# Sums of squares of two norms in 32-column quarters of the array, in an eight-core decoder step, with new orders of work

## The chip, the cores and the metric

The program runs on the 8 cores of one Trainium2 chip. Every core runs the same instructions on its own share of the batch and never waits for another core. The time of a run is that of its slowest core, in microseconds (us) of device time. Each core has five engines that run side by side and wait for one another through counters: TensorE (PE, matmuls; PEld is its loading of weights), VectorE (DVE), ScalarE (ACT), GpSimd (POOL), which here only starts the transfers of weights, and SyncE (SP), which starts the other transfers.

## The reference

The program computes two layers of a decoder, for 2048 prompt tokens and 128 sampled tokens on each core. In each layer stand four norms: before the mixers (kind 1 in the code), after the mixers (kind 2), before the feed-forward part (kind 3) and after it (kind 4).

```
def rmsnorm(x, g):
    xf = x.astype(jnp.float32)
    y = xf * lax.rsqrt(jnp.mean(xf * xf, axis=-1, keepdims=True) + EPS)
    return (y * g.astype(jnp.float32)).astype(x.dtype)
...
    for l in range(DEPTH):
        h = rmsnorm(x, norm_mix_pre[l])
        (a_b, a_c, a_u, b_p, c_q, c_f, c_i, c_g, d_a, d_g) = jnp.split(h @ w_in[l], N_BLOCKS, axis=-1)
        ... four mixers: ya, yb, yc, yd
        mix = jnp.concatenate([ya, yb, yc, yd], axis=-1) @ w_out[l]
        x = x + rmsnorm(mix, norm_mix_post[l])
        h = rmsnorm(x, norm_ffn_pre[l])
        ff = (jax.nn.silu(h @ w_gate[l]) * (h @ w_up[l])) @ w_down[l]
        x = x + rmsnorm(ff, norm_ffn_post[l])
```

The mean runs over the 1024 model features.

## The kernel before

Activations lie transposed: features on the 128 partitions, in 8 tiles k, and tokens along the free dimension. A tile of tokens has 544 columns (512 of the prompt, 32 sampled), and every matmul over it is made in two halves of 272 columns. There are 4 such tiles and 2 layers, so 8 units of work, numbered g = 0 to 7.

**Stages.** The program is software-pipelined. Stage i (0 to 9) does the mixers of unit i together with the feed-forward part of unit i-1, and the last norm (kind 4) of unit i-2 with its residual sum. Stage 0 has no feed-forward part beside it, stage 8 has no mixers, stage 9 is the last norm alone. The functions `mixer_steps`, `ffn_steps` and `tail_steps` list the steps of each part in their fixed order. The table `PLACES` says, for each of PE, ACT and DVE and for each stage, how many mixer or tail steps come ahead of each feed-forward step (one digit in base 36 for each), and `schedule` merges the two lists by it. An engine then works strictly in that order and waits wherever an input or a buffer is missing. The order of the weight transfers on POOL follows the order on PE (`unit_order`), over 9 slots of weights.

**Names of steps.** `g` and `u` j are the gate and up projections of feed-forward tile j (16 matmuls each), `d` m a the down projection (22 matmuls for each half a). ACT turns `g` into TMPF (silu) and DVE multiplies it with `u` into ACTB. `bp`, `ac`, `au`, `ab`, `cf`, `cq`, `dg`, `da`, `gg`, `v` are projections from H for the mixers, `cv` is a convolution by matmuls with 32 columns of weights (UDX, DWX), `ca` and `cb` are attention chunks, `wo` is the output projection, `h` and `h3` make the normed inputs H and HF on DVE, `r2` and `r4` are the residual sums on DVE. `stats` of a kind is the norm's sum of squares on PE and the factor from it on ACT.

**A norm.** ACT writes the squares of 8 tiles, bf16, to SQM (SQF for kind 4). PE multiplies each with a matrix of ones (ONEB), 16 matmuls of 128 by 272 that accumulate, so that every partition holds the sum over all features. ACT makes the factor with two functions, Ln and then Exp (RSTM, or RSTF for kind 4). DVE applies it.

**PSUM.** The mixers have four banks (`pm`), the feed-forward part four others (`pf`). A step takes its banks only when the reader of what stood there has finished (`Banks.take`). All `g` steps share one pair of banks and all `u` steps the other pair.

**Rows of x.** When `r4` has finished tile k of unit i-2, SP loads tile k of unit i into XB and stores the result (`load_x`, `store_x`). ACT squares XB for the first norm of unit i (`sq`). On POOL the transfer of the weights of gate 10 waits until all 8 tiles of that x have landed.

Of the kernel before, what the change touches and what calls it, by code (L numbers as in the profile page):

```python
# [9 lines left out]
ALU = mybir.AluOpType  # L10
# [144 lines left out]

def mixer_steps(g):

    st = [("sq", g, q) for q in range(4)] + [("stats", g, 1)] + [("h", g, q) for q in range(4)]
# [9 lines left out]
    st += [("wo", g, m) for m in range(8)] + [("stats", g, 2)] + [("r2", g, k) for k in range(9)]  # L168
    st += [("stats", g, 3)] + [("h3", g, q) for q in range(4)]
# [12 lines left out]
def tail_steps(g):  # L182
    return [("stats", g, 4)] + [("r4", g, k) for k in range(8)]
# [6 lines left out]
        "90000a0050002360a0432221031203208a00000000005000000000000000",  # L190
        "0d0000000000000000050000a005000290a0432221031230208a00000050",
        "d000000000000000050000a005000290a0432221031203208a0000005000",
        "0d0000000000000000050000a006000290a0432221031230208a00000050",
        "d000000000000000050000a005000290a0432221031203208a0000005000",
        "0d0000000000000000050000a005000290a0432221031230208a00000050",
        "d000000000000000050000a005000290a0432221031203208a0000005000",
        "090000000000000000000000000000000000000000000000000000000000",
# [4 lines left out]
        "900000e010002090a0405040203020508020202010200600000000000000",  # L202
        "009000000000101010105000e0001000b0a0405040200802000a03030205",
        "9000000000101010105000e0001000b0a0405040203007000a0303020500",
        "009000000000101010105000f0001000b0a0405040200802000a03030205",
        "9000000000101010105000e0001000b0a0405040203007000a0303020500",
        "009000000000101010105000e0001000b0a0405040200802000a03030205",
        "9000000000101010105000e0001000b0a0405040203007000a0303020500",
        "009000000000000000000000000000000000000000000000000000000000",
# [4 lines left out]
        "06020803030601070c0404030202050b0002020102030000000000000000",  # L214
        "01020201020600000000020209030106080c040403020000000000000000",
        "030102020600000000020209030106080c04040302020000000000000000",
        "01020201020600000000020209030107080c040403020000000000000000",
        "030102020600000000020209030106080c04040302020000000000000000",
        "01020201020600000000020209030106080c040403020000000000000000",
        "030102020600000000020209030106080c04040302020000000000000000",  # L220
        "010202010201000000000000000000000000000000000000000000000000",
# [82 lines left out]
def ps_all(f):  # L304
    return halves(f)[:, :, 0:272]
# [14 lines left out]
def build_program():  # L320
# [35 lines left out]
    with ExitStack() as es:  # L356
        def sb(name, shape, dt):
            return es.enter_context(nc.sbuf_tensor(name, shape, dt))
# [21 lines left out]
        ONEB = sb("ONEB", [128, 128], BF16)  # L380
        EPSC = sb("EPSC", [128, 1], F32)
# [170 lines left out]
        def tensor(pe):  # L552
# [200 lines left out]
            steps = {"stats": stats, "ac": ac, "au": au, "ab": ab, "bp": bp, "dg": dg, "da": da, "bw": bw, "cv": cv, "cq": cq,  # L753
# [8 lines left out]
        def scalar(act):  # L762
# [5 lines left out]
            def stats(g, kind):  # L768
                R = RSTF if kind == 4 else RSTM
# [165 lines left out]
            steps = {"sq": sq, "stats": stats, "ac": ac, "bp": bp, "bw": bw, "dg": dg, "cv": cv, "zb": zb, "ln1": ln1, "ln2": ln2,  # L935
# [10 lines left out]
        def vector(dve):  # L946
            nt_user = [None, None]

# [6 lines left out]
            def dw(g):  # L955
                l = g // NTILE
                if l == 1:
                    dve.wait_ge(pe_done, ("Dc", 3, 1))
                dve.tt(DWX[:], CST[:, C_I4:C_I4 + 32].unsqueeze(1).broadcast_to([128, 64, 32]),
                       PAR[:, P_DX + 64 * l:P_DX + 64 * l + 64].unsqueeze(2).broadcast_to([128, 64, 32]), ALU.mult).then_inc(  # L960
                           dve_done, ("dw", l))

# [75 lines left out]
            def pb(g, c):  # L1038
                t, pp, ps_ = g % NTILE, PBp[:, c], PBs[:, c]
                iw = CST[:, C_IW + c:C_IW + c + 1]  # L1040
                if c == 1:
# [7 lines left out]
                    dve.tt(T2s[:, :, 15:23], T1s[:, :, 15:23], T1s[:, :, 7:15], ALU.add).then_inc(dve_done, ("t2s", g, c))  # L1049
                dve.wait_ge(dve_done, ("t2s", g, c))  # L1050
# [229 lines left out]
            def up(g, j):  # L1280
# [257 lines left out]
```

## Time and profile before

| | |
|---|---|
| median of 3 runs | 1689.64 us (1687.6 to 1891.82) |
| the profiled execution | 1688.21 us |
| its span, slowest core (core 1) | 1686.7 us |
| spans of the 8 cores | 1682.4 to 1686.7 us |
| mean granted clock of TensorE | 0.976 to 0.980 of full speed |
| PE busy | 1582.3 us (94%) |
| DVE, ACT, POOL busy | 838.8, 744.2, 516.9 us |

Busy time is the union of an engine's instructions. The profiled execution's own time lies 1.5 us above its span. The span contains stage 0, with PE waiting often, then seven stages of nearly 198 us each with both parts side by side, then a shorter stage 8 and the last norm.

### The profile page before, as it was taken

How to read it: one execution, taken by the hardware profiler on the slowest of the kernel's cores; microseconds unless marked ns; L12 is line 12 of the kernel's file. 1: busy time of each engine (PE TensorE's matmuls, PEld its weight loads, DVE VectorE, ACT ScalarE, POOL GpSimd, SP SyncE). 2: the span in 40 equal slices, each digit the busy share in tenths (PEclk: the TensorE clock that was granted, in tenths of full speed). 3: DMA queues.
4: the chain of work that ended last, by engine and by line, in shares of the span. 5: the costliest groups of instructions: out<-in, count | busy, mean ns of one | idle time of the engine just before them, and what ended most of it. 6: DMA issues, size and time to landing. Idle time of an engine off the chain costs nothing.

```text
span 1686.7 us, 37948 instructions; the slowest of 8 cores (1682.4 to 1686.7 us)
## 1 busy us (share of the span) xinstructions
PE 1582.3 (94%) x14064; PEld 1280.3 (76%) x14064; DVE 838.8 (50%) x1790; ACT 744.2 (44%) x1173; POOL 516.9 (31%) x966
## 2 busy tenths in 40 slices
PE   5756999999999999999999999999999999999995
PEld 3534877888878877888778888788877888788884
DVE  4745553435553565445653755535654455535212
ACT  2545356333555325543356435553255533564111
POOL 3401433323234333323423233122233422222220
PEclk9957999999999999999999999999999999999998
DMA  9923897876669867648956697676588975545542
GB/s 218 245 71 107 192 205 183 157 208 208 165 147 193 284 172 204 162 144 251 220 167 169 198 235 187 122 130 225 158 190 201 216 245 142 151 125 161 173 133 91
DMA packets 127060, 301.71 MB, mean 179 GB/s; under 512 B 23424, under 2 KB 36864, under 8 KB 126592
## 3 DMA queue, kind: packets, MB, share of 16 engines
q0 software_dynamic: 90688, 246.67, 59.2%
q1 hardware_dynamic: 36192, 52.60, 9.8%
q8 instruction: 117, 1.92, 0.5%
q14 instruction: 63, 0.52, 0.1%
HBM read 289.30 MB, written 70.97 MB: 214 GB/s over the span
## 4 chain that ended last, share of the span: by engine, by line
PE 83%; ACT 7%; DVE 5%; issue 3%; DMA 1%; SPq 1%; DVEq 0%; ACTq 0%
PE pf L95 53%; PE pm L95 30%; ACT L101 3%; SPq L131 1%; ACT RSTM L101 1%; DVE NTMP L112 1%; DMA XB<-xT 1%; ACT TMPF L101 1%; DVE H L112 1%; ACT MR L101 1%; ACT KTOK L101 1%; DVE FFR L104 1%; DVE MR L112 0%; ACT FFR L101 0%; DMA UDX<-FFR 0%
## 5 line engine op out<-in xcount | busy, mean ns | idle before, releaser
L95 PE MATMUL pf<-HF,WR 128*128 128x272 bf16 x5632 | 674.3, 280 | 7.6 <-ACT TMPF L101 6.9
L95 PEld LDWEIGHTS pf<-HF,WR 128*128 128x128 bf16 x5632 | 546.3, 98 | 116.8 <-issue 16.8
L131 POOL DMA_DIRECT2D WR<-wb x530 | 284.7, 539 | 750.4 <-PE pf L95 437.3
L95 PE MATMUL pf<-ACTB,WR 128*128 128x272 bf16 x2816 | 332.9, 279 | 0.0
L95 PEld LDWEIGHTS pf<-ACTB,WR 128*128 128x128 bf16 x2816 | 274.1, 98 | 51.7 <-issue 1.4
L95 PE MATMUL pm<-H,WR 128*128 128x272 bf16 x2240 | 275.1, 283 | 13.5 <-ACT FFR L101 3.9
L104 DVE TENSOR_TENSOR ACTB<-pf,TMPF 128x544 bf16<-128x544 f32 x176 | 127.4, 724 | 293.1 <-PE pf L95 222.2
L95 PEld LDWEIGHTS pm<-H,WR 128*128 128x128 bf16 x2240 | 218.0, 98 | 66.4 <-issue 25.0
L101 ACT ACTIVATE TMPF<-pf 128x544 f32<-128x544 f32 x176 | 109.6, 623 | 305.3 <-PE pf L95 283.3
L101 ACT ACT_TABLE_LOAD x116 | 148.8, 1283 | 66.4 <-PE pm L95 38.1
L101 ACT ACTIVATE MR<-pm 128x544 f32<-128x544 f32 (+4 forms) x184 | 94.6, 524 | 180.2 <-PE pm L95 180.0
L95 PE MATMUL pm<-MIX,WR 128*128 128x272 bf16 x1024 | 122.2, 282 | 2.5 <-ACT MR L101 1.8
L112 DVE SCALAR_TENSOR_TENSOR NTMP<-MR,PAR,RSTM 128x544 f32<-128x544 f32 x64 | 49.9, 780 | 140.3 <-ACT RSTM L101 140.3
L95 PEld LDWEIGHTS pm<-MIX,WR 128*128 128x128 bf16 x1024 | 100.2, 98 | 23.5 <-issue 4.4
L131 POOL DMA_DIRECT2D wb<-WR x174 | 96.6, 555 | 64.6 <-DMA WR<-w_in_u 35.5
L101 ACT ACTIVATE FFR<-pf 128x544 f32<-128x544 f32 x64 | 39.8, 622 | 136.1 <-PE pf L95 136.1
L101 ACT ACTIVATE SQM<-XB 128x544 bf16<-128x544 f32 x128 | 79.8, 652 | 36.1 <-DVE XB L104 24.8
L95 PE MATMUL pm<-SQM,ONEB 128*128 128x272 bf16 x448 | 66.0, 295 | 29.0 <-ACT SQM L101 28.4
L131 POOL DMA_DIRECT2D WR<-w_down_u x96 | 51.0, 535 | 130.3 <-PE pf L95 65.1
L95 PEld LDWEIGHTS pm<-SQM,ONEB 128*128 128x128 bf16 x448 | 42.6, 99 | 46.8 <-issue 39.3
L112 DVE SCALAR_TENSOR_TENSOR NTMP<-FFR,PAR,RSTF 128x544 f32<-128x544 f32 x64 | 49.8, 779 | 49.4 <-ACT RSTF L101 49.4
L112 DVE SCALAR_TENSOR_TENSOR HF<-XB,PAR,RSTM 128x544 bf16<-128x544 f32 x64 | 45.2, 781 | 51.2 <-ACT RSTM L101 51.2
(124 smaller groups left out, 1281.7 us busy)
## 6 DMA issues: line engine op xcount, KB each, us to landing
WR<-wb POOLq DMA_DIRECT2D x498, 256.0 KB, 3.8
wb<-WR POOLq DMA_DIRECT2D x158, 256.0 KB, 6.6
WR<-w_down_u POOLq DMA_DIRECT2D x64, 256.0 KB, 5.8
WR<-w_gate_u POOLq DMA_DIRECT2D x43, 256.0 KB, 6.0
WR<-w_up_u POOLq DMA_DIRECT2D x43, 256.0 KB, 6.3
WR<-w_in_u POOLq DMA_DIRECT2D x40, 256.0 KB, 9.2
XB<-xT SPq DMA_DIRECT2D x32, 272.0 KB, 9.7
x<-FFR SPq DMA_DIRECT2D x32, 272.0 KB, 9.1
```

What stands on the lines that cost most here:

```text
L95: return Ins(self.h and self.h.matmul(out, lhsT=lhsT, rhs=rhs, start=start, stop=stop))
L101: return Ins(self.h and self.h.activation(out=out, in_=in_, func=func, **kw))
L104: return Ins(self.h and self.h.tensor_tensor(out=out, in0=in0, in1=in1, op=op))
L112: return Ins(self.h and self.h.scalar_tensor_tensor(out=out, in0=in0, scalar=scalar, in1=in1, op0=op0, op1=op1))
L131: return Ins(self.h and self.h.dma_start(out=out, in_=in_))
```

## The change

Two of the four norms get their sum of squares in another way: kind 4 for all 8 units, and kind 1 for all units but the first. That is 15 norms. Instead of 16 matmuls with all 128 columns of ones, PE makes 16 matmuls with 32 columns of ones. Tile 4q+b goes to quarter b of the array, so that four tiles are summed on 32 partitions each (step `stats`, group `part`). DVE then copies the partial sums from PSUM as bf16 (PSUMH) and writes what the rounding left as a second bf16 tile (PSUML). A new step `sum` multiplies both with a matrix of 1/32 (PARTB), 4 matmuls, which gives the whole sum on every partition. ACT makes its factor after `sum`. The matmuls of `stats` now begin when all 8 squares are there, where each pair waited for its own square before.

The three tables of places are new in every stage. One wait in the pooling mixer now names a later event (the key `t4s`).

```
+def in_groups(g, kind):
+    return (g > 0 and kind == 1) or kind == 4
+def norm_steps(g, kind):
+    return [("stats", g, kind)] + ([("sum", g, kind)] if in_groups(g, kind) else [])
...
 PLACES = {
     "PE": (
         "",
-        "90000a0050002360a0432221031203208a00000000005000000000000000",
-        "0d0000000000000000050000a005000290a0432221031230208a00000050",
...
+        "513080230300233217603323220014011066020000100010000000200159",
+        "0101600001100000302102061322120280b042032210224020a000324500",
...
             def stats(g, kind):
-                f = mbank.take(pe, ("nst", kind, g), 2 if kind in (3, 4) else 0, 2, act_done, ("ln", kind, g))
...
+                f = mbank.take(pe, ("part", kind, g), bank, 2, dve_done, ("low", kind, g))
                 for k in range(8):
                     pe.wait_ge(act_done, ("sq", kind, g, k))
-                    mm = two_halves(f, ONEB[:], src[:, k], k, 8)
-                mm.then_inc(pe_done, ("nst", kind, g))
+                for q in range(2):
+                    for a in range(2):
+                        for b in range(4):
+                            mm = pe.matmul(f[32 * b:32 * b + 32, a * 512:a * 512 + 272], ONEB[:, 0:32],
+                                           src[:, 4 * q + b, a * 272:(a + 1) * 272], q == 0, q == 1)
+                mm.then_inc(pe_done, ("part", kind, g))
+
+            def sum_parts(g, kind):
+                f = mbank.take(pe, ("nst", kind, g), 2 if kind in (3, 4) else 0, 2, act_done, ("ln", kind, g))
+                pe.wait_ge(dve_done, ("high", kind, g))
+                two_halves(f, PARTB[:], PSUMH[:], 0, 2)
+                pe.wait_ge(dve_done, ("low", kind, g))
+                two_halves(f, PARTB[:], PSUML[:], 1, 2).then_inc(pe_done, ("nst", kind, g))
...
+            def low(g, kind):
...
+                dve.copy(halves(PSUMH[:]), f).then_inc(dve_done, ("high", kind, g))
+                dve.wait_ge(dve_done, ("high", kind, g))
+                dve.tt(halves(PSUML[:]), f, halves(PSUMH[:]), ALU.subtract).then_inc(dve_done, ("low", kind, g))
```

**First place: PE at the start of stage 5**, which stands for stages 3, 5 and 7. Rows with pf and HF are `g` and `u` steps of 16 matmuls, SQF is the norm of kind 4, SQM the norm of kind 1. Before:

```order
329 L95 MATMUL pf<-ACTB,WR 128x272 x44
330 L95 MATMUL pm<-SQF,ONEB 128x272 x16
331 L95 MATMUL pf<-HF,WR 128x272 x272
332 L95 MATMUL pm<-SQM,ONEB 128x272 x16
333 L95 MATMUL pf<-HF,WR 128x272 x80
334 L95 MATMUL pm<-H,WR 128x272 x96
```

And after the change:

```order
375 L95 MATMUL pf<-HF,WR 128x272 x16
376 L95 MATMUL pm<-SQF,ONEB 32x272 x16
377 L95 MATMUL pf<-HF,WR 128x272 x16
378 L95 MATMUL pm<-PSUMH,PARTB 128x272 x2
379 L95 MATMUL pm<-PSUML,PARTB 128x272 x2
380 L95 MATMUL pf<-HF,WR 128x272 x224
381 L95 MATMUL pm<-SQM,ONEB 32x272 x16
382 L95 MATMUL pf<-HF,WR 128x272 x16
383 L95 MATMUL pm<-PSUMH,PARTB 128x272 x2
384 L95 MATMUL pm<-PSUML,PARTB 128x272 x2
385 L95 MATMUL pf<-HF,WR 128x272 x80
386 L95 MATMUL pm<-H,WR 128x272 x64
```

The norm of kind 4 stood ahead of all feed-forward steps; now its first part comes after `g` 0 and its `sum` after `u` 0. The norm of kind 1 came after 17 feed-forward steps and now comes after 16.

**Second place: ACT at the start of stage 5.** TMPF is the silu of a `g` step, RSTM the norm of kind 3 of the stage before, RSTF the norm of kind 4, SQM<-XB the squares for kind 1. Before:

```order
514 L101 ACTIVATE RSTM<-pm,EPSC 128x544
515 L101 ACTIVATE RSTM<-RSTM 128x544
516 L101 ACTIVATE FFR<-pf 128x544
517 L101 ACTIVATE SQF<-pf 128x544
518 L101 ACTIVATE RSTF<-pm,EPSC 128x544
519 L101 ACTIVATE RSTF<-RSTF 128x544
520 L101 ACTIVATE TMPF0<-pf 128x544
```

And after the change:

```order
506 L101 ACTIVATE RSTM<-pm,EPSC 128x544
507 L101 ACTIVATE RSTM<-RSTM 128x544
...
512 L101 ACTIVATE TMPF0<-pf 128x544
513 L101 ACTIVATE RSTF<-pm,EPSC 128x544
514 L101 ACTIVATE RSTF<-RSTF 128x544
515 L101 ACTIVATE TMPF1<-pf 128x544
516 L101 ACTIVATE TMPF0<-pf 128x544
```

Before, the Ln and Exp of the two norms followed each other with only copies and squares between them; now the silu of `g` 0 stands between them.

**Third place: PE in the middle of stage 5**, from `cf` 0 to `cq` 1. Rows with pm and H are mixer projections. Before:

```order
338 L95 MATMUL pf<-HF,WR 128x272 x64
339 L95 MATMUL pm<-H,WR 128x272 x16
340 L95 MATMUL pm<-MR,PWB 128x272 x2
341 L95 MATMUL pf<-HF,WR 128x272 x16
342 L95 MATMUL pm<-H,WR 128x272 x96
343 L95 MATMUL pf<-HF,WR 128x272 x32
344 L95 MATMUL pm<-H,WR 128x272 x16
345 L95 MATMUL pm<-WR,H 128x256 x32
```

And after the change:

```order
394 L95 MATMUL pm<-H,WR 128x272 x16
395 L95 MATMUL pm<-MR,PWB 128x272 x2
396 L95 MATMUL pf<-HF,WR 128x272 x16
397 L95 MATMUL pm<-H,WR 128x272 x64
398 L95 MATMUL pf<-HF,WR 128x272 x32
399 L95 MATMUL pm<-H,WR 128x272 x48
400 L95 MATMUL pm<-WR,H 128x256 x32
```

The first run of six projections was `cf` 1, `dg` 0, `da` 0, `dg` 1, `da` 1, `cq` 0. Now `g` 15 and `u` 15 come ahead of `da` 1, and `cq` 0 follows `da` 1 later. In stages 2, 4 and 6 `g` 16 and `u` 16 come between `da` 1 and `cq` 0.

## Rows read from the trace of the kernel before

**Rows 1.** The page, busy time, share of the span and instructions of each engine.

```profile
PE 1582.3 (94%) x14064; PEld 1280.3 (76%) x14064; DVE 838.8 (50%) x1790; ACT 744.2 (44%) x1173; POOL 516.9 (31%) x966
```

**Rows 2.** Timeline of PE, start of stage 5: start, length, what, [idle before].

```profile
948.30 2.02 PE L95 MATMUL pm<-SQF,ONEB 128*128 128x272 bf16 x16
950.15 3.87 PE L95 MATMUL pf<-HF,WR 128*128 128x272 bf16 x32
954.46 27.96 PE L95 MATMUL pf<-HF,WR 128*128 128x272 bf16 x240 [0.43 <-ACT TMPF L101]
982.25 2.02 PE L95 MATMUL pm<-SQM,ONEB 128*128 128x272 bf16 x16
...
990.28 3.87 PE L95 MATMUL pf<-HF,WR 128*128 128x272 bf16 x32 [0.46 <-ACT TMPF L101]
```

**Rows 3.** Timeline of PE, one convolution step of stage 5.

```profile
1056.17 2.02 PE L95 MATMUL pf<-HF,WR 128*128 128x272 bf16 x16
1058.12 1.91 PE L95 MATMUL pm<-UDX,DWX 128*32 128x512 bf16 x32
1059.96 0.29 PE L98 MATMUL pm<-IDOB,MR 128*128 128x128 bf16 x2
```

**Rows 4.** Timeline of PE, window 1058.10 to 1058.14 alone.

```profile
1058.12 0.40 PE L95 MATMUL pm<-UDX,DWX 128*32 128x512 bf16 x4
```

**Rows 5.** Weight loads by form, 785 to 983 us: count, busy, mean ns.

```profile
L95 PEld LDWEIGHTS pm<-UDX,DWX 128*32 128x32 bf16 x64 | 1.6, 96 | 1.9 <-issue 0.7
```

**Rows 6.** The page's costliest groups: count, busy, mean ns, idle before.

```profile
L104 DVE TENSOR_TENSOR ACTB<-pf,TMPF 128x544 bf16<-128x544 f32 x176 | 127.4, 724 | 293.1 <-PE pf L95 222.2
```

**Rows 7.** Timeline of ACT, the norm of kind 1 in stage 5.

```profile
984.35 1.28 ACT L101 ACT_TABLE_LOAD   x1 [0.94 <-PE pm L95]
...
986.45 0.66 ACT L101 ACTIVATE RSTM<-RSTM 128x544 f32<-128x544 f32 x1
988.11 1.28 ACT L101 ACT_TABLE_LOAD   x1 [1.00 <-DVE H L112]
989.41 0.62 ACT L101 ACTIVATE TMPF<-pf 128x544 f32<-128x544 f32 x1
```

**Rows 8.** Timeline of PE, middle of stage 5.

```profile
1005.11 5.72 PE L95 MATMUL pf<-HF,WR 128*128 128x272 bf16 x48
1010.97 3.87 PE L95 MATMUL pm<-H,WR 128*128 128x272 bf16 x32
...
1014.90 7.58 PE L95 MATMUL pf<-HF,WR 128*128 128x272 bf16 x64
1022.62 2.02 PE L95 MATMUL pm<-H,WR 128*128 128x272 bf16 x16
...
1026.89 9.43 PE L95 MATMUL pm<-H,WR 128*128 128x272 bf16 x80 [0.17 <-issue]
1036.77 2.02 PE L95 MATMUL pm<-H,WR 128*128 128x272 bf16 x16 [0.46 <-ACT FFR L101]
```

**Rows 9.** SP's loads of x in stage 5: duration, first and last start.

```profile
L131 SPq DMA_DIRECT2D XB<-x x8: 319/320/383, 953.7 to 968.3; - x8
...
DMA to landing us min/median/max: 3.7/7.5/14.5
```

**Rows 10.** The same in stage 6, which began at 1146.1.

```profile
L131 SPq DMA_DIRECT2D XB<-x x8: 319/320/538, 1154.7 to 1169.8; - x8
...
DMA to landing us min/median/max: 4.7/8.0/9.2
```

**Rows 11.** Windows of stage 5: busy time (instructions) of each engine, PEclk, DMA share, GB/s.

```profile
969.00:977.00 8.00, 8.00 (x71) 6.76 (x70) 1.45 (x2) 3.88 (x7) 1.07 (x2) 1.00 1.02 298
```

**Rows 12.** Timelines of ACT, then PE, in stage 1.

```profile
153.74 4.47 ACT L101 ACTIVATE SQM<-XB 128x544 bf16<-128x544 f32 x8
...
163.41 5.72 PE L95 MATMUL pf<-HF,WR 128*128 128x272 bf16 x48 [0.73 <-ACT TMPF L101]
...
267.11 0.39 PE L95 MATMUL pm<-MR,IDOB 128*128 128x272 bf16 x2 [0.60 <-ACT MR L101]
```

More of the change, by code:

```diff
@@ L153, in of @@
         return self.where[group]
+def in_groups(g, kind):
+    return (g > 0 and kind == 1) or kind == 4
+def norm_steps(g, kind):
+    return [("stats", g, kind)] + ([("sum", g, kind)] if in_groups(g, kind) else [])
 def mixer_steps(g):
-    st = [("sq", g, q) for q in range(4)] + [("stats", g, 1)] + [("h", g, q) for q in range(4)]
+    st = [("sq", g, q) for q in range(4)] + norm_steps(g, 1) + [("h", g, q) for q in range(4)]
     dw = [("dw", g)] if g % NTILE == 0 else []
@@ L167, in mixer_steps @@
            ("hq", g), ("hn", g), ("hm", g)]
-    st += [("wo", g, m) for m in range(8)] + [("stats", g, 2)] + [("r2", g, k) for k in range(9)]
-    st += [("stats", g, 3)] + [("h3", g, q) for q in range(4)]
+    st += [("wo", g, m) for m in range(8)] + norm_steps(g, 2) + [("r2", g, k) for k in range(9)]
+    st += norm_steps(g, 3) + [("h3", g, q) for q in range(4)]
     return st
@@ L182, in tail_steps @@
 def tail_steps(g):
-    return [("stats", g, 4)] + [("r4", g, k) for k in range(8)]
+    return norm_steps(g, 4) + [("r4", g, k) for k in range(8)]
 PLACES = {
@@ L380, in build_program @@
         ONEB = sb("ONEB", [128, 128], BF16)
+        PARTB = sb("PARTB", [128, 128], BF16)
+        PSUMH = sb("PSUMH", [128, W], BF16)
+        PSUML = sb("PSUML", [128, W], BF16)
         EPSC = sb("EPSC", [128, 1], F32)
@@ L558, in stats @@
             def stats(g, kind):
-                f = mbank.take(pe, ("nst", kind, g), 2 if kind in (3, 4) else 0, 2, act_done, ("ln", kind, g))
                 src = SQF if kind == 4 else SQM
+                bank = 2 if kind in (3, 4) else 0
+                if not in_groups(g, kind):
+                    f = mbank.take(pe, ("nst", kind, g), bank, 2, act_done, ("ln", kind, g))
+                    for k in range(8):
+                        pe.wait_ge(act_done, ("sq", kind, g, k))
+                        mm = two_halves(f, ONEB[:], src[:, k], k, 8)
+                    mm.then_inc(pe_done, ("nst", kind, g))
+                    return
+                f = mbank.take(pe, ("part", kind, g), bank, 2, dve_done, ("low", kind, g))
                 for k in range(8):
                     pe.wait_ge(act_done, ("sq", kind, g, k))
-                    mm = two_halves(f, ONEB[:], src[:, k], k, 8)
-                mm.then_inc(pe_done, ("nst", kind, g))
+                for q in range(2):
[10 more added lines that the diff above has]
+                two_halves(f, PARTB[:], PSUML[:], 1, 2).then_inc(pe_done, ("nst", kind, g))
             def proj(g, name, group, bank, reader, key, banks=mbank):
@@ L768, in stats, with norm @@
             def stats(g, kind):
+                if not in_groups(g, kind):
+                    norm(g, kind)
+            def norm(g, kind):
                 R = RSTF if kind == 4 else RSTM
@@ L933, in down @@
                 act.act(halves(SQF[:, m]), f, AF.Square).then_inc(act_done, ("sq", 4, g, m))
-            steps = {"sq": sq, "stats": stats, "ac": ac, "bp": bp, "bw": bw, "dg": dg, "cv": cv, "zb": zb, "ln1": ln1, "ln2": ln2,
+            steps = {"sq": sq, "stats": stats, "sum": norm, "ac": ac, "bp": bp, "bw": bw, "dg": dg, "cv": cv, "zb": zb, "ln1": ln1, "ln2": ln2,
                      "ln4": ln4, "cq": cq, "cf": cf, "p1b": p1b, "p1c": p1c, "p1d": p1d, "gg": gg, "v": v, "ca": ca, "cb": cb,
@@ L961, in dw @@
                            dve_done, ("dw", l))
+            def low(g, kind):
+                if not in_groups(g, kind):
+                    return
+                f = ps_all(mbank.of(("part", kind, g)))
+                dve.wait_ge(pe_done, ("part", kind, g))
+                if last_parts:
+                    dve.wait_ge(pe_done, ("nst",) + last_parts[-1])
+                last_parts.append((kind, g))
+                dve.copy(halves(PSUMH[:]), f).then_inc(dve_done, ("high", kind, g))
+                dve.wait_ge(dve_done, ("high", kind, g))
+                dve.tt(halves(PSUML[:]), f, halves(PSUMH[:]), ALU.subtract).then_inc(dve_done, ("low", kind, g))
             def h(g, q):
```

54 lines of the change are left out of this document (28 added, 26 removed).

## The prediction

> **What bounds the kernel now.** I read the page first: PE is busy for 94% of the span, DVE and ACT for half of it or less [rows 1]. So a microsecond counts only if PE's row of work gets shorter or PE waits less. Next I read the timeline of PE through one stage, stage 5, which has 197.8 us, from 948.3 [rows 2] to 1146.1, where stage 6 begins [rows 10]. The reader should see two things in it. First, 16 matmuls of 272 columns take 1.85 us (948.30 to 950.15), 0.116 each, with nothing between them; the lengths printed, 2.02, hold the modelled end of the last one. Second, what PE loses is a handful of short waits, and each is found by taking 0.116 per matmul from one row to the next: 0.60 before 954.46, 0.62 before 990.28 [rows 2], 0.30 before 1010.97, 0.30 before 1022.62, 0.61 before 1036.77 [rows 8]. PE never waits for weights in that stretch. Third, I read ACT's timeline for what a norm costs after PE: its load of function tables starts only after PE is done, and from PE's last matmul (984.10) to the end of the Exp (987.11) pass 3.0 us. The next silu loads its table again, and only once its own `g` has ended at 987.81, so the pair of banks is free 2.5 us after `g`, while `u` covers 1.85 of them [rows 7]. That is the 0.62.
>
> **The price of one norm.** Before: 1.85. After: 4 passes of quarters, 4 matmuls of `sum`, and two changes of the array's shape.
> The convolution step has the same shape, 32 columns of weights. Four of its matmuls start within 0.04 us [rows 4], and its 32 matmuls of 512 columns take 1.84 us (1058.12 to 1059.96) [rows 3]; 8 passes at 0.116 x 512/272 = 0.218 are 1.75, so four quarters cost one pass, and 0.09 is left for the change of shape. On the way in it is 0.10 (1056.17 to 1058.12 less 1.85). Loading 32 columns of weights takes 96 ns [rows 5], less than the 116 of a pass.
> So the new norm is 0.46 + 0.46 + 0.19 = 1.12, and saves 0.74. Bounds: 0.93 if the changes of shape are free, and a loss of 0.66 if each quarter is a pass of its own.
> By the Trainium skill (TensorEngine Tiling (Array Packing), Key Properties) changing the tiling mode drains the array. The trace shows less: a full drain would have held the convolution until 1058.19, where the last `g` matmul ends, and it started at 1058.12. With a full drain at all 26 changes the sum would be 26 x 0.07 = 1.8 us higher. The page TensorE: Matmul & The Clock Gate of the Trainium skill (Measured speedup vs the span model) has four tiles 3.07 times as fast, not 4; with that ratio a pass is 0.151 and the sum another 1.8 higher, while the 1.84 us above speak for the full 4.
>
> The saving counts only where PE is not waiting for the squares: in 12 norms of stages 2 to 7 and one of stage 8. DVE gets two operations for each, at most 0.72 each as the product that reads PSUM [rows 6] (an operation with one PSUM input; the copy is no longer than that and hardly under half of it). DVE has the time, and `sum` stands 1.85 us after the quarters, about as long as 0.3 to hand over and 2 x 0.72 take.
>
> **Odd stages (3, 5, 7).** (a) Two norms: -1.48. (b) The start of the stage. Let X be the end of `sum`, which now comes 1.85 (`g` 0) + 0.65 + 1.85 (`u` 0) + 0.46 = 4.8 after the stage begins. ACT must load the table for the Ln anew, since a silu now stands between this norm and the last. Its Exp ends at X + 3.0, the silu of `g` 1 then needs 1.28 + 0.62, and `g` 2 can start at X + 5.2; PE is there at X + 3.7. Wait 1.5 where 0.60 was: +0.9. (c) The waits before `au` 1 and `cf` 0, both on DVE's products for bank release, go, because DVE finishes these ahead of the next feed-forward product: -0.6. (d) `cq` 0 waited for ACT to empty the bank of `dg` 1 [rows 8]; two feed-forward steps now stand between: -0.6. (e) Rows of x. The residual sums follow X, so loads of x run until 23.8 us into the stage, not 20.0 [rows 9]. Stage 6 did just that (last at 1169.8, 23.7 in) and each row landed within 9.2 [rows 10]. With 8.6 the last lands at 32.4, its square is ready at 33.4, and the quarters now need all squares before they start. PE is there at 16 x 1.85 + 1.12 + 1.5 = 32.3: +1.1. Bounds: no wait if it lands in 7.5, the median [rows 9], and 7.0 if it takes 14.5. Sum -0.7, three times: **-2.0**.
>
> **Even stages (2, 4, 6).** Norms -1.48, `cf` 0 -0.3, `cq` 0 -0.6. `cb` 3 and `cb` 4 now stand side by side and share a bank, with ACT's copy between: +0.4, as for the 0.61 of (d) without the 0.2 for changes of shape that go. The quarters for kind 1 come 35.1 in; x lands at about 33. Sum -2.0, three times: **-5.9**. The 0.6 after each norm's silu stays in all stages, as `g`, `u`, `g` still follow each other there.
>
> **Stage 8**, one norm: -0.7. **Stage 1.** The squares for the norm of kind 1 end at 158.2 [rows 12] whatever PE does, so nothing is saved. The quarters start after them, then DVE's two operations and `sum` follow `g` 0, and the silu of `g` 0 comes after the norm on ACT. PE's clock was granted in full only from about 158; now PE idles until then, so `g` 0 may run at the lower of its two levels. `g` 1 then starts at 165.6 to 167.3 instead of 163.41, and PE has one `g` less behind it when the mixers begin: +2.2 to +3.9, I take +3.0. `cq` 0 and the head norm (0.60 before 267.11) lose their waits: -1.2. Sum **+1.8**. **The last norm** has no cover: quarters 0.46, less the 0.2 of the pair it replaces, DVE 1.5, and two hand-overs of 0.3, all ahead of ACT's last table load: **+2.4**. Other short waits (the head norm later by a down step): an allowance of -0.3 in six stages, **-1.8**.
>
> **The sum** is -2.0 - 5.9 - 0.7 + 1.8 + 2.4 - 1.8 = -6.2 us. The profiled execution took 1688.2 (span 1686.7), 1.4 under the median shown. So **1682**.
>
> **Rivals.**
> *Late rows of x, slower than before.* In the window from 969 to 977 the DMA engines have no room left (share 1.02) [rows 11], and in stage 5 a row took 14.5 us [rows 9]. If the later loads meet that in stages 3, 5 and 7, each waits 7.0 instead of 1.1: 3 x 5.9 = 17.7, **1700**. It decides from 10.7 us to land, 2.1 more than I take, where the three stages eat the gain. Against it: stage 6 with the same late start stayed under 9.2. Chance 0.12.
> *Quarters one after another*, so that the change doesn't do what it says: 13 x 1.40 = 18.2 more, **1700**. Against it stand rows 3 and 4. 0.04.
> *The new orders cost nothing where I see new waits* (b, e and the start of stage 1): -3 x 2.0 - 3.0, **1673**. For it: the order of ACT and DVE may leave slack that a reading by hand misses. 0.20.
> *They also clear most of the 0.6 waits on silu* and the remaining copies: about 1.5 more in each of six stages, **1664**. Against it: the `g`, `u`, `g` after each norm. 0.07.
> My forecast, 1676 to 1689, has 0.55; 0.02 is left for what I don't see.
>
> **Numbers.** The range that leaves out 2 in 10 goes from the middle between the last two cases, 1668, to 1692, where rows of x come partly late. A measurement of this kernel tells about 2% from no change, here 33.8 us. A gain of that size needs three times the saving of all 13 norms; a loss needs late x in all stages and serial quarters as well. So 0.02 faster, 0.95 within, 0.03 slower.
>
> **What the changed profile would show.** Each quarter group of 16 takes 0.5 to 0.65 on PE, each `sum` 0.46. Stages 3, 5, 7 last 197.1, stages 2, 4, 6 about 195.8. In odd stages PE waits 1.5 before `g` 2, for ACT's TMPF, and about 1 before the quarters of SQM, for ACT. No wait stands before `cq` 0. Stage 1 ends no earlier than before, and the last table load starts 2.4 later after the last `d` step. The prediction fails if rows of x take over 11 us, if quarters cost a pass each, or if the even stages don't shrink by 2.

## The result and the profile after

The changed kernel took 1707.1 us (median of 4 runs) against 1689.6: 1.0101 of the kernel before, 95% interval 1.0081 to 1.0121. It is 1% slower where 0.4% faster was forecast, and 15 us above the upper end of the range. The profiled execution took 1706.9 us (span 1705.4), 18.7 more than that of before. Of each kernel some executions ran with half of the cores or all at a lower clock and took some per cent longer (1891.8 before, 1971.6 after); every ratio here, and every time of an experiment, leaves them out.

The head of the page (what it is made of, as in [rows 1]) and two of its groups and the head of its chain of waits:

```profile
span 1705.4 us, 38152 instructions; the slowest of 8 cores (1689.6 to 1705.4 us)
PE 1578.0 (93%) x14124; PEld 1272.9 (75%) x14124; DVE 859.7 (50%) x1821; ACT 749.7 (44%) x1179; POOL 516.4 (30%) x966
PE 76%; DVE 7%; DMA 6%; ACT 6%; issue 3%; SPq 1%; DVEq 0%; ACTq 0%; POOL 0%; POOLq 0%
L95 PE MATMUL pf<-HF,WR 128*128 128x272 bf16 x5632 | 686.2, 280 | 15.9 <-ACT TMPF L101 15.3
L95 PE MATMUL pm<-SQM,ONEB 128*128 128x272 bf16 (+1 forms) x448 | 55.5, 304 | 38.4 <-ACT SQM L101 37.1
```

and the same two groups of the kernel before, with the chain's head:

```profile
PE 83%; ACT 7%; DVE 5%; issue 3%; DMA 1%; SPq 1%; DVEq 0%; ACTq 0%
L95 PE MATMUL pf<-HF,WR 128*128 128x272 bf16 x5632 | 674.3, 280 | 7.6 <-ACT TMPF L101 6.9
L95 PE MATMUL pm<-SQM,ONEB 128*128 128x272 bf16 x448 | 66.0, 295 | 29.0 <-ACT SQM L101 28.4
```

The same 5632 feed-forward matmuls are busy 11.9 us longer and wait 8.3 longer, for silus; the sums of squares (SQM) are busy 10.5 less, as they should (7 norms at 2.02 less 0.65 are 9.6), and wait 9.4 longer, for squares. DMA has come into the chain with 6%, where it had 1%. And the cores have moved apart: 1689.6 to 1705.4, before 1682.4 to 1686.7. The slowest core sets the time.

Stage 7 on the slowest core shows how a wait arises. PE's timeline of its start (columns as in [rows 2]; the stage begins at 1355.56):

```profile
1357.51 0.65 PE L95 MATMUL pm<-SQF,ONEB 128*32 128x272 bf16 x16
1358.09 2.03 PE L95 MATMUL pf<-HF,WR 128*128 128x272 bf16 x16
1359.97 0.39 PE L95 MATMUL pm<-PSUMH,PARTB 128*128 128x272 bf16 x2
1360.20 0.39 PE L95 MATMUL pm<-PSUML,PARTB 128*128 128x272 bf16 x2
1360.43 3.87 PE L95 MATMUL pf<-HF,WR 128*128 128x272 bf16 x32
1365.63 14.99 PE L95 MATMUL pf<-HF,WR 128*128 128x272 bf16 x128 [1.32 <-ACT TMPF L101]
1383.32 9.24 PE L95 MATMUL pf<-HF,WR 128*128 128x272 bf16 x64 [2.71 <-ACT TMPF L101]
1392.49 0.65 PE L95 MATMUL pm<-SQM,ONEB 128*32 128x272 bf16 x16
```

Four quarters at once, as forecast: from 1357.51 to 1358.09 pass 0.58, which is 0.46 and a change of shape. The wait of 1.5 before `g` 2 is there (1365.63 less 1360.43 and 3.71 is 1.49). What I had not seen in advance is the row at 1383.32: PE waits 2.9 us (2.71 idle) before `g` 6 for a silu, and then 64 matmuls take 9.17 us where 7.42 is due. ScalarE's timeline there, and below it the time that the eight rows of x of this stage took from issue to landing, show why:

```profile
1375.20 0.62 ACT L101 ACTIVATE TMPF<-pf 128x544 f32<-128x544 f32 x1 [3.08 <-PE pf L95]
1375.73 1.74 ACT L101 ACTIVATE SQM<-XB 128x544 bf16<-128x544 f32 x3
1381.89 0.66 ACT L101 ACTIVATE SQM<-XB 128x544 bf16<-128x544 f32 x1 [4.43 <-DMA XB<-x]
1382.46 0.61 ACT L101 ACTIVATE TMPF<-pf 128x544 f32<-128x544 f32 x1
```

```profile
DMA to landing us min/median/max: 4.7/9.5/10.6
```

ScalarE does its work in order. The squares of rows 0 to 3 of x stand ahead of the silu of `g` 5; row 3, issued as the fourth of eight, landed 26.3 us into the stage; the silu, ready since 1378.6, waited behind its square until 1382.46, and PE behind the silu. The Trainium skill (TensorE: Matmul & The Clock Gate, Architectural detail: the array is 16× 32×32, not 1× 128×128) has ScalarE's queue strictly first in, first out; by that rule a silu cannot pass a square, and the trace agrees.

The 1.75 us on top are the clock. Two windows of that stretch (columns as in [rows 11]):

```profile
1378.00:1380.00 2.00, 2.00 (x20) 1.68 (x19) 1.58 (x3) 0.00 (x0) 0.81 (x2) 1.00 0.99 299
1384.00:1386.00 2.00, 2.00 (x12) 1.37 (x10) 0.00 (x0) 0.00 (x0) 0.00 (x0) 0.53 1.02 401
```

PE was granted the full 2.4 GHz before the wait; behind it the mean over 2 us is 0.53, so nearly all of them ran at the level of 1.2.

In stages 2 to 4 the wait stands before the quarters themselves, and in stages 2 and 3 the lower clock follows it too. Stage 2:

```profile
394.35 1.10 PE L95 MATMUL pm<-SQM,ONEB 128*32 128x272 bf16 x16 [2.32 <-ACT SQM L101]
395.38 3.13 PE L95 MATMUL pf<-HF,WR 128*128 128x272 bf16 x16
398.35 0.40 PE L95 MATMUL pm<-PSUMH,PARTB 128*128 128x272 bf16 x2
```

From 394.35 to 398.35 pass 4.0 us, where the same steps take 2.6 without a wait ahead of them (387.81 to 390.39 in e1, below).

### The profile page after: what moved, and what is told of

The parts are those of the page before. It is cut to its first block, busy times and chain, and to the rows that moved or that the text cites. A ratio compares the mean times of both kernels' runs of the same rounds, so it can differ in the third digit from the quotient of the medians.

```text
span 1705.4 us, 38152 instructions; the slowest of 8 cores (1689.6 to 1705.4 us)
## 1 busy us (share of the span) xinstructions
PE 1578.0 (93%) x14124; PEld 1272.9 (75%) x14124; DVE 859.7 (50%) x1821; ACT 749.7 (44%) x1179; POOL 516.4 (30%) x966
## 4 chain that ended last, share of the span: by engine, by line
PE 76%; DVE 7%; DMA 6%; ACT 6%; issue 3%; SPq 1%; DVEq 0%; ACTq 0%; POOL 0%; POOLq 0%
PE pf L95 48%; PE pm L95 28%; ACT L101 2%; DMA XB<-x 2%; DMA XB<-xT 2%; DVE FFR L104 2%; DVE NTMP L112 2%; DMA WR<-w_in_u 2%; SPq L131 1%; DMA wb<-WR 1%; DVE ACTB L104 1%; ACT TMPF L101 1%; ACT RSTM L101 1%; ACT KTOK L101 1%; ACT FFR L101 0%
## 5 line engine op out<-in xcount | busy, mean ns | idle before, releaser
L95 PE MATMUL pf<-HF,WR 128*128 128x272 bf16 x5632 | 686.2, 280 | 15.9 <-ACT TMPF L101 15.3
L95 PE MATMUL pm<-SQM,ONEB 128*128 128x272 bf16 (+1 forms) x448 | 55.5, 304 | 38.4 <-ACT SQM L101 37.1
L95 PEld LDWEIGHTS pm<-SQM,ONEB 128*128 128x128 bf16 (+1 forms) x448 | 34.9, 101 | 53.9 <-issue 48.0
## 6 DMA issues: line engine op xcount, KB each, us to landing
x<-FFR SPq DMA_DIRECT2D x32, 272.0 KB, 10.5
```

The lines of the kernel that those rows point to most:

```text
L95: return Ins(self.h and self.h.matmul(out, lhsT=lhsT, rhs=rhs, start=start, stop=stop))
```

## The experiments

Each group of experiments ran beside the kernel before, which lay between 1687.9 and 1691.3 us; the ratios are to it. Three theories for the 25 us between 1682 and 1707. **Late rows**: squares wait for rows of x, on ScalarE ahead of silus. **New small waits**: at the end of the attention and elsewhere in the new orders. **Quarters**: their chain over VectorE and back costs more than it saves.

### e1: the squares of other rows

```
- act.wait_ge(x_in[g % 2][k], ("x", g));  square of XB[g % 2][:, k]
+ act.wait_ge(dve_done, ("x2", g - 1, 7)); square of XB[(g + 1) % 2][:, k]
```

For units 2 to 7 this norm's squares no longer wait for the rows of x and no longer read them: the kernel leaves out their true sum, and its results are wrong by that.

> The changed kernel, but ScalarE's squares for the norm of kind 1 read the rows of the tile before (long in SBUF) in place of the rows of x that are being loaded; so this norm's sums are of other numbers, and nothing else differs. Late rows of x (my theory of the miss): the waits that the squares put before `g` 6, before the quarters and before `sum` 1 go. On the slowest core they held 16 us in six stages, on the quickest 6; so 1690 to 1696 us against 1707, cores within 6 us of each other where they are 16 us apart now, and stages 3, 5, 7 at 198.5 to 199. Rival, the new orders' own small waits (at the end of the attention, at the seam) are all of the loss: 1704 to 1707, nothing moves.

1694.2 us, 1.002 of the kernel before (0.9998 to 1.0042): its distance to that kernel falls from 17.1 us to 3.4, so 13.7 come back. Stages 3, 5, 7 last 198.1 on every core (core 1 of the changed kernel: 202.1, 201.9, 202.6), the cores are within 8.3 us. PE's start of stage 7 has one wait left, that before `g` 2:

```profile
1349.16 22.40 PE L95 MATMUL pf<-HF,WR 128*128 128x272 bf16 x192 [1.32 <-ACT TMPF L101]
1371.50 0.65 PE L95 MATMUL pm<-SQM,ONEB 128*32 128x272 bf16 x16
```

So late rows cost the slowest core 13.7 us: shown. On core 1 stages 2 to 7 are 16.8 us longer in the changed kernel than in e1. The forecast had 3.3 of these, so 13.5 of the 25 us between forecast and result are late rows, and 11 to 12 are something else. One wait stays in e1: on core 7 PE waits 2.5 us before `g` 10 of stage 4, for its weights.

### e2 and e6: the stores behind the loads, in the changed kernel and in the one before

```
  for k in range(8):
      wait x4 of row k; load_x(i, k)
-     store_x(i - 2, k)
+ for k in range(8):
+     store_x(i - 2, k)
```

> The changed kernel, but on SP's queue all eight loads of rows of x of a stage are issued first and the eight stores of the finished tile only behind them (now load and store alternate). Late rows of x, because loads wait behind stores of 278 KB each: the last row lands 5 to 6 us after its issue in place of 9 to 12, at about 29 to 30 us of the stage; PE's waits before the quarters go; 1692 to 1697 us. Rival, the rows are late because the weights' transfers fill the DMA engines whatever the stores do: the last row lands within 1 us of where it did, 1705 to 1707. Second rival: the stores now come too late for their reader (`ac` 0 on ScalarE at some 45 us of the stage waits for them): a new wait before `au` 0 or `ab` 0 of over 1 us in each stage, 1700 to 1712.

1696.1, 1.0023 (0.9998 to 1.0048). In stage 7 of core 1 the rows now land like this:

```profile
DMA to landing us min/median/max: 2.8/5.3/6.4
```

The last row of a stage lands at 29.4 to 31.4 us into it, not at 33.5 to 36.7, and no wait for a square is left. 13 us come back, with the true rows squared. But on two cores a wait of 2.1 and 2.7 us stands before `g` 10 of stage 2, and on one of them 2.0 in stage 5, for the weights: POOL issues them behind the last row of x, and now they meet all the stores.

By the Trainium skill (DMA: Bandwidth & Descriptors, Queues, rings and completion order) each DMA engine takes the queues it has work for in turn, packet by packet. So what stands ahead in SP's own queue delays a row of x, and the stores' place in it decides between x and weights; the medians of 9.5 us with a store ahead of each load and 5.3 without agree.

> The kernel before, with the stores of a stage issued behind its eight loads. Its TensorE had no wait for x that I could see (the last row landed at 31 to 34 us of the stage, the norm read it at 35.7 to 39.4): the rows land 3 to 5 us earlier and the time stays, 1687 to 1693 us against 1692. Rival, late rows already cost the kernel before some 0.5 us per stage and core: 1684 to 1688, with the cores' spans closer together.

1687.8 against 1687.9 (ratio 1.0, 0.9991 to 1.001). The kernel before had no wait for x to lose; the new orders made it.

### e3 and e4: new orders with full norms, old orders with quarters

e3 keeps every place and does 16 matmuls of 128 columns where the quarters stood; e4 sets `stats`, one `g` or `u`, and `sum` where the old norm stood.

> The new orders with the old arithmetic: at the place of the quarters the full 16 matmuls of 128 columns, no copies on VectorE, no matmuls at the place of `sum`, ScalarE's Ln at the place of `sum`. The quarters are worth what their rows say (0.74 us of TensorE each, 13 effective norms, less where their chain of copies makes a wait): 1712 to 1717 us against 1707. Rival, the quarters and their chain over VectorE and back are themselves what cost the time: this runs faster than the changed kernel, 1695 to 1703.

> The old orders with the new arithmetic: quarters where the full norm stood, the two sums one matmul group of the feed-forward later, the copies on VectorE ahead of the ACTB product of that group, ScalarE's Ln behind the silu of a `g` that lies between. If the new orders are what costs: 1680 to 1690 us, below or at the kernel before (1689.6); rows of x are issued some 2.5 us later than before in stages 3, 5, 7 (7.5 us in place of 5.4). Rival, the quarters' own chain costs more than the 9.6 us that they save: 1695 to 1705.

e3: 1698.5, 1.0045 (1.0028 to 1.0063). e4: 1707.5 (two executions, no interval) against 1691.3. Both rivals seemed right: quarters cost 9 and 16 us. The traces say where. PE at the start of stage 5 in e4:

```profile
956.68 0.65 PE L95 MATMUL pm<-SQF,ONEB 128*32 128x272 bf16 x16 [1.38 <-ACT SQF L101]
959.65 5.75 PE L95 MATMUL pf<-HF,WR 128*128 128x272 bf16 x48
966.25 2.01 PE L95 MATMUL pf<-HF,WR 128*128 128x272 bf16 x16 [0.84 <-ACT TMPF L101]
969.71 22.40 PE L95 MATMUL pf<-HF,WR 128*128 128x272 bf16 x192 [1.45 <-DVE ACTB L104]
```

A full norm reads its eight squares one after the other and starts 1.6 us before it needs the last. Quarters wait for all eight (1.38 here, right behind `d` 7.1). And `sum` at the end of a pair (`u`, `sum`, `g`) puts the Ln between two silus that PE needs soon. In even stages 0.6 becomes 1.5, twice; in odd ones the wait behind the norm of kind 4 becomes 1.0 and 1.6 (the last two rows), that behind kind 1 becomes 1.5. Each of these eats the 0.74. In e3 the wait before `g` 2 of stages 3, 5, 7 is 0.56 again, and late squares cost core 1 some 11 us, not 17. So this is a matter of places; what quarters are worth in a good place is left to e15.

### e5: the end of the attention, on TensorE alone

```
stages 3, 5, 7
- g 21, ca 4, cb 3, u 21, cb 4, d 0.0
+ g 21, ca 4, u 21, cb 3, d 0.0, cb 4
stages 2, 4, 6
- cb 3, cb 4, d 1.0, d 1.1, hn
+ cb 3, d 1.0, cb 4, d 1.1, hn
```

> The kernel of e2 (stores behind the loads), and in TensorE's order `cb` 3 and `cb` 4 are set apart again: in stages 3, 5, 7 `u` 21 stands between `ca` 4 and `cb` 3 and `d` 0.0 between `cb` 3 and `cb` 4 (on VectorE ACTB 21 ahead of the steps of `cb` 3), in stages 2, 4, 6 `d` 1.0 between `cb` 3 and `cb` 4. If the adjacent steps are what costs (1.67 us before `cb` 3 in odd stages, 1.02 before `cb` 4 in even ones, against 0.1 to 0.2 of switches that come instead): 1.45 us less in three stages and 0.8 in three: 6.8 in all, 1689 to 1691 us against 1696.9. Rival, the wait only moves to `hn`, which now stands one step behind `cb` 4 in place of two (the squares of O come late): 0.7 or more ahead of `hn` in even stages, 1693 to 1697.

1700.5, 1.0071 (1.0057 to 1.0085): slower than e2, whose ratio was 1.0023. The rival, and more. PE's timeline in stage 4 of core 3, and the window of the 22 matmuls from 902.86 (columns as in [rows 11]):

```profile
897.15 2.71 PE L95 MATMUL pf<-ACTB,WR 128*128 128x272 bf16 x22
901.19 0.39 PE L95 MATMUL pm<-MR,IDOB 128*128 128x272 bf16 x2 [1.33 <-ACT MR L101]
902.86 6.93 PE L95 MATMUL pf<-ACTB,WR 128*128 128x272 bf16 x44 [0.73 <-ACT SQF L101]
```

```profile
902.86:907.06 4.20, 4.20 (x22) 2.88 (x23) 1.18 (x2) 4.19 (x7) 0.23 (x1) 0.59 0.85 114
```

`hn` waits 1.5 us for ScalarE's squares of O, which start only after `cb` 4; the next 22 matmuls wait again and then run at 0.59 of the clock, 4.2 us for 2.55. In odd stages `cb` 3 got rid of its wait and 1.1 us stood before `d` 0.0, for the silu of `g` 21 that stood behind `ca` 4 on ScalarE. The experiment didn't test what it should: a step moved on one engine moves the wait.

### e7 and e8: a first candidate

Stages 3, 5, 7 in the changed kernel's order of stage 6; stores behind loads as in e2; e5's edit for even stages in all; full norms in stage 1 (old order) and for the last one. e8 is e7 with full norms.

> A kernel put together from what the traces showed: stores behind loads; stages 3, 5, 7 in the order of stage 6 (the sum of kind 4 between `g` 1 and `u` 1, wait 0.62 where the changed kernel's odd stages have 1.48); `cb` 4 one step behind `cb` 3; the norm of stage 1 and the last of all with full columns, stage 1 in the old order. Six stages at 195.8 to 196.5 us against 197.9 before (13 us less), stages 0 and 1 as before, the tail as before: 1675 to 1680 us against 1692. Rival, the odd stages need their own place (the slots of the weights come round otherwise) and the later rows of x block there: stages 3, 5, 7 at 198 or more, 1683 to 1690.

> The kernel of e7 with the old arithmetic in every norm: 16 matmuls of 128 columns at the quarters' place, no copies, no matmuls at the place of `sum`, Ln and Exp still at that place. Quarters worth 0.74 us where the sum has a good place: 12 of them, 8 to 9 us slower than e7. Rival, the quarters' chain gives it all back wherever it stands: within 2 us of e7.

e7: 1694.9, 1.0039 (1.0024 to 1.0054). e8: 1708.4 (two executions), 1.0116 (1.0096 to 1.0136). The expectation of e7, 1675 to 1680, failed. Stages 6 and 7 of e7 last 198.0 and 198.1, alike, so the odd stages don't need a place of their own; 1.5 us of that is e5's mistake (1.5 and 1.2 of waits against 1.0 and 0.2), made in six stages. e8's distance of 13.5 holds 1.66 of slow clock behind that same wait, in most stages of seven cores, so it is no price of a norm. The waits for the weights of `g` 10 are there too. PE in stage 5 of core 0, and the DMA issues around it (number, size, median us to landing):

```profile
993.71 2.01 PE L95 MATMUL pf<-HF,WR 128*128 128x272 bf16 x16 [1.63 <-DMA WR<-w_gate_u]
996.99 2.01 PE L95 MATMUL pf<-HF,WR 128*128 128x272 bf16 x16 [1.26 <-DMA WR<-w_up_u]
```

```profile
x<-FFR SPq DMA_DIRECT2D x8, 272.0 KB, 10.5
WR<-w_gate_u POOLq DMA_DIRECT2D x3, 256.0 KB, 10.3
```

### e9 to e12: a second candidate

e9 takes the end of the attention from the old even stages on all three engines at once, and issues the stores once PE is done with `g` 8. e10 is e9 with full norms, e11 is e9 with the changed kernel's end of the attention, e12 is e9 with loads and stores alternating.

```
+ sp.wait_ge(pe_done, ("used", (i - 1, "gate", 8)))
  for k in range(8):
      store_x(i - 2, k)
```

> The kernel of e7 with two things changed. The end of the attention (from `u` 18 on TensorE, `g` 19 on ScalarE, `u` 19 on VectorE) is taken over from the old even stages on all three engines at once, since e5 and e7 showed that a step moved on TensorE alone only moves the wait (1.49 us ahead of `hn`, 1.20 in it, in place of 1.02). And the eight stores of a stage are issued only when TensorE has done with `g` 8, because in e7 the weights of `g` 10 to `g` 11, issued at 31.5 us behind the last row of x, waited behind eight stores and landed at 41.8 where TensorE wanted them at 40. If both readings hold: stages 2 to 7 at 195.5 us (stage 6 of the changed kernel is 196.5, less 1.0), no wait ahead of `g` 10: 1674 to 1678 us against 1688 to 1692. Rival, the late stores now collide with the transfers behind them (the weights of the projections, the spread of `ud`), or `ac` 0 on ScalarE waits for them: 1 us or more in each stage, 1681 to 1688.

> The kernel of e9 with full-column norms at the same places (no copies, no matmuls at `sum`). Now no row of x is late and no wait stands behind: the quarters by themselves. By their rows 12 times 0.74: 8 to 9 us slower than e9. Rival, a full norm takes its squares one by one and starts before the last is there, and its Ln needs no chain over VectorE: it gains that back where it stands, within 3 us of e9.

> The kernel of e9 with the end of the attention as the changed kernel's even stages have it (`cb` 4 right behind `cb` 3). If that adjacency costs 1.02 us and its neighbours 0.1: 1.0 in each of six stages, 6 us slower than e9. Rival, the wait is hidden behind a later one anyway: within 1.5 us of e9.

> The kernel of e9 with the changed kernel's issue of loads and stores, one store behind each load. Late rows of x as in the changed kernel, but in six stages of the even kind: the last row at 33 to 36 us against 35.2 for the quarters of the norm of kind 1; by the changed kernel's even stages on its slow cores (3.6, 0.5 and 0 us) 1 to 2 us per stage: 6 to 12 us slower than e9. Rival, with all stages of the even kind rows are in time: within 2 us of e9.

Against 1690.0: e9 1704.1 (1.0068, 1.004 to 1.0096), e10 1707.2 (1.0099, three executions), e11 1699.6 (1.0045), e12 1687.3 (0.9982, 0.9968 to 0.9996). The rival of e9 named the cause, though its 1681 to 1688 was far too low: `ac` 0 on ScalarE waits until the stores have left FFR, the silu of `g` 11 stands behind it, and PE waits 7.2 us before `g` 12 in stage 3 of core 4. That drowns the comparisons with e10 and e11, except in stages 6 and 7, where no store is late. There e9 has 196.6 and 196.5, e10 197.7 and 197.8. e11 has 196.5 and 196.4: no worse. The old end of the attention saved 1.0, and the old end of the stage, which came with it, took 0.97 back at the start of the next. I put that down to the squares of `d` 7.1 on ScalarE when I wrote e13; the trace shows another wait. Stage 7 of core 0 in e9:

```profile
1335.13 1.60 PE L95 MATMUL pf<-HF,WR 128*128 128x272 bf16 x12
1337.04 0.39 PE L95 MATMUL pf<-HF,WR 128*128 128x272 bf16 x2 [0.30 <-DVE HF L112]
1337.73 0.39 PE L95 MATMUL pf<-HF,WR 128*128 128x272 bf16 x2 [0.30 <-DVE HF L112]
1338.05 0.65 PE L95 MATMUL pm<-SQF,ONEB 128*32 128x272 bf16 x16
```

In the old end only 44 matmuls, not 66, stand between the norm of kind 3 and `g` 0, so VectorE still makes the last two tiles of HF when `g` 0 reads them: 0.47 us each, and none before the quarters. In stage 2, which has no such end ahead of it, e9 lasts 195.4 to 195.6 on all cores, as expected. e12 was to be 6 to 12 us slower than e9 and is 17 faster: it has none of e9's waits for stores.

### e13 to e15: the third candidate

From the first `wo` of a stage on the changed kernel's even order stands again. e13 alternates loads and stores; in e14 each store is three rows behind its load; e15 is e14 with full norms.

```
  load_x(i, k)
- store_x(i - 2, k)
+ if k >= 3:
+     store_x(i - 2, k - 3)
```

> The kernel of e12 (loads and stores alternating), but from the first `wo` of a stage on in the changed kernel's even order again: the old end of the stage had left the squares of `d` 7.1 to ScalarE's last place and with it a wait of 1.07 us before the four quarters in stages 3 to 7. If that is all: five stages 1.07 us shorter, 1681 to 1684 us against 1687.9 for e12. Rival, the stages shorter by 1 us meet later rows of x (issued 0.9 us earlier, but so is their reader): 1686 or more.

> The kernel of e13 with each store three rows behind its load (the last three stores behind the last load). Between e2 (all stores behind: rows at 30 us, but weights of `g` 10 late by up to 3 us) and alternating (rows at 34 to 36, weights in time). If both waits come from one full set of DMA engines, the last row lands at 32 to 33.5 us, `g` 10 waits at most 0.5: 1678 to 1681 us, 2 to 3 less than e13, cores closer together. Rival, what rows gain weights lose: same as e13 within 1 us.

> The kernel of e14 with full-column norms at the same places. In the undisturbed stages 6 and 7 of e10 against e9 a stage with two full norms was 1.0 and 1.3 us longer (I had taken 1.48). Quarters worth that: 6 stages and stage 8 at 1.15 and 0.7: 7 to 9 us slower than e14. Rival, as in e3 against the changed kernel, full norms bear late squares better and gain it back: within 3 us of e14 or faster.

Against 1690.2: **e13 1679.9** (0.9948, 0.9914 to 0.9982), **e14 1677.8** (0.9936, 0.9907 to 0.9965), e15 1683.8 (0.9967, 0.9941 to 0.9992). e14 beats both kernels, by 0.6 and 1.6%. Its head:

```profile
span 1675.8 us, 38148 instructions; the slowest of 8 cores (1667.6 to 1675.8 us)
PE 1571.5 (94%) x14116; PEld 1267.7 (76%) x14116; DVE 856.7 (51%) x1817; ACT 749.3 (45%) x1179; POOL 515.9 (31%) x966
```

Stages 3 and 7 last 195.5 to 195.7 on all cores, before 197.8 to 199.3. On three cores that I read the last row of x lands at 32.3 to 34.4 us in stages 3 and 5, and `g` 10 and `u` 10 together wait up to 0.8 for weights. Stage 5 still loses 2.4 and 2.9 on cores 4 and 7: 0.8 before the quarters, 1.3 and 2.0 before `g` 10 for its weights; stage 2 loses 1.6 on one. Between e13 and e14 lie 2 us, within both intervals, so that the stores' place is worth this is not shown. e13 and e14 came out a little below what was expected. e15's stages 3 and 7 last 196.8: two full norms cost 1.3 more than two of quarters, 0.65 each where I had taken 0.74. With rows in time and `sum` between `g` and `u`, quarters pay. The two intervals overlap slightly, while the stages, alike on all cores, show it; the 6 us of the whole time fit, below the 7 to 9 expected.

### e16: the changed kernel with the old end of the attention

```
stages 3, 5, 7, TensorE
- u 17, g 18, ca 1, u 18, cv 1, g 19, cb 0, u 19, ca 2, cb 1, g 20, ln 1, u 20,
-   ca 3, cb 2, g 21, ca 4, cb 3, u 21, cb 4, d 0.0, d 0.1, hn
+ u 17, ca 1, cv 1, g 18, cb 0, u 18, ca 2, cb 1, g 19, ln 1, u 19, g 20,
+   ca 3, cb 2, u 20, ca 4, g 21, cb 3, u 21, d 0.0, cb 4, d 0.1, hn
```

> The changed kernel, with the end of the attention (from `u` 17 or 18 to the first `wo`) as in the kernel before on all three engines, and nothing else. This is the term that my prediction had left at 0.4 us in even stages and nothing in odd ones. By the gaps of the two kernels: 4.8 less 3.5 us in odd stages, 4.1 less 3.0 in even ones, 6.9 us in all: 1699 to 1701 against 1707. Rival, the wait only moves (as in e5) : 1705 or more.

1700.1 against 1690.2, 1.0057 (1.0027 to 1.0087). But five of its ten executions lie at 1695.0 to 1697.4 and five at 1702.8 to 1710.7, so this median is a time that none of them had, and that it falls into the expected 1699 to 1701 is luck; I go by stages. Stage 6 lasts 195.6 to 195.7 on seven cores, 0.9 less than in the changed kernel. Stage 7 of core 7 lasts 197.2 with 0.5 of waits for squares in it; without them 196.7, 1.4 less than the 198.1 of e1. The waits are gone and none has come: 3 x 1.4 + 3 x 0.9 = 6.9, as expected. The stages show it; the whole time doesn't settle it. The lower five lie 11 us below the changed kernel, which ran on another chip, 4 more than these waits, and what the 4 are stays open.

## Why the prediction was wrong

**It failed at term (e), rows of x, and at the rival built on it.** I took 8.6 us to land and 32.4 for the last row; it landed at 33.5 to 35.0 in odd stages, 9 to 11 us after its issue. Worse, I looked at the last row alone, against the quarters. The new order of ScalarE puts the squares of rows 0 to 3 ahead of the silu of `g` 5, so a row in the middle, landing at 25 to 27, holds PE. And in the even stages I wrote that no wait would come: 2.5 us before the quarters in stage 2 on core 1. On that core I had 3.3 us of waits for x in three stages, and there were 16.8, +13.5: 7.3 of waits before the quarters in stages 2 to 5, 4.7 before `g` 6 in stages 5 and 7, and 4.7 of lower clock behind the waits of 2.5, 2.6 and 2.9 in stages 2, 3 and 7, a term that the sum put at nothing. (e1 takes away the forecast's 3.3 too and gave 13.7 from slowest core to slowest core.) The rival had the cause and the sign, and gave it too small a chance with 0.12. That its 1700 lies near is partly luck: it had one row of 14.5 us and a wait of 7.0 before the quarters of each odd stage, and here rows took 9 to 12, no wait was above 2.9 on that core, and stage 2, the silu and the clock did the rest. The row that should have counted was the 14.5 of [rows 9] with the share of 1.02 of [rows 11], not the quiet 9.2 of stage 6 [rows 10].

**Cores.** I read one core. In the kernel before all cores had room and agreed to 4.3 us. Once that is used up, each loses when its own transfers are late, and the slowest counts: 1705.4 and 1689.6 for the same program in one execution.

**The end of the attention was not in the sum for odd stages.** There `cb` 3 stands right behind `ca` 4 on one bank with a copy on ScalarE between, as I had seen for `cb` 3 and `cb` 4 in even ones and for `dg` 1 and `cq` 0. Stage 5:

```profile
1094.35 0.28 PE L98 MATMUL pm<-IDOB,MR 128*32 128x128 bf16 x2
1094.56 0.21 PE L95 MATMUL pm<-MR 64*32 64x32 bf16 x4
1096.26 0.30 PE L95 MATMUL pm<-AT,V 128*64 128x128 bf16 x4 [1.49 <-ACT KTOK L101]
```

With its neighbours 1.4 per odd stage; in even stages 0.9 where I had 0.4. That is 5.7 us (e16).

**(d) moved on.** No wait stands before `cq` 0, but 0.40 to 0.69 before `cq` 1, its new neighbour: six times, 2.9 us in all, found by reading the timelines only and tested by no run. The **allowance of -1.8** for other short waits had no row behind it, and nothing came of it. With 13.5, 5.7 and 2.9 this 1.8 accounts for 24 of 25 us. Small terms hold the rest, and a little more: the norm's 0.65 for 0.74, the 2.4 and 2.7 of the next paragraph, and `sum` of kind 1, which I let follow without a wait, while PE waits 0.38 before it in stage 6 for VectorE's copies. The account closes to about 1 us, no better.

**What held.** The price of a norm: 0.46 and 0.46 with 0.1 for each change of shape; 0.65 gained instead of 0.74 (e15). Four quarters cost one pass. (b), 1.49 before `g` 2. (c), no wait before `au` 1 and `cf` 0. The 0.6 after each norm's silu stayed. Stages 0 and 1 together came out 2.4 longer on core 1, for 1.8. The last norm, on PE and on ScalarE:

```profile
1683.84 0.65 PE L95 MATMUL pm<-SQF,ONEB 128*32 128x272 bf16 x16 [1.44 <-ACT SQF L101]
1686.31 0.39 PE L95 MATMUL pm<-PSUMH,PARTB 128*128 128x272 bf16 x2 [1.82 <-DVE PSUML L104]
```

```profile
1687.01 1.28 ACT L101 ACT_TABLE_LOAD   x1 [3.31 <-PE pm L95]
```

Its last table load comes 3.93 us behind the last square (1683.08), before 1.26 (1668.28 after 1667.02): 2.7 for 2.4. By my own criteria two of three failures came in: the even stages shrank by 1.1 at most, and rows took up to 12 us.

## What to carry to other kernels

Before trusting a new order, take for each in-order engine the instruction that waits for a transfer and list what stands behind it: a square ahead of a silu makes a DMA's spread a wait of the bottleneck, on the unluckiest of eight cores. A grouped reduction that needs all inputs at once, and a hand-over in the middle, is worth its shorter time only where its inputs are early and its reader stands beside a slack slot (here `sum` between `g` and `u`). Move a step on all engines at once or not at all (e5 against e16), and let loads and stores of one queue take turns according to who is read first.

## What I had not expected of the hardware

- Waits of 2.5, 2.6 and 2.9 us on PE (stages 2, 3 and 7 of core 1) were followed by 1.4, 1.5 and 1.75 us of lost clock, the wait of 7.2 in e9 by 1.7, not more (16 matmuls in 3.6 us for 1.85), and two waits of 1.5 and 0.9 within 2 us (e5) by 1.65: 22 matmuls took 4.20 us for 2.55 at a granted 0.59, 64 took 9.17 for 7.42 with 0.53 in the window. A single wait of 1.9 before `g` 6 in stage 5 left the next 64 matmuls at their 7.4. The Trainium skill (TensorE: Matmul & The Clock Gate, HAM oscillation — how this bites in real kernels) has matmuls behind a wait for data restart at the lower clock; the waits of 2.5 us and more agree, the one of 1.9 shows that not every wait costs it.
- Four column tiles gave all of a factor of four at 272 columns: 16 matmuls in 0.46 us, and 0.09 to 0.12 for each change of shape.
- Putting eight stores behind eight loads took the median landing of a row from 9.5 to 5.3 us (stage 7 of core 1, changed kernel and e2), while gate weights issued in the same stretch of stage 5 on core 0 went from 7.5 us to 10.3 (changed kernel and e7).
